# A state-space projection with weights stationary and 256 tokens moving

## The edit

x's chunk is made by `columns_unit`: a 128 x 128 block of the weights is stationary and all 256 tokens move, so the sums stand with channels in partitions. rstd, which was one factor per partition, becomes a factor per column: at the start VectorE scales the identity by it, TensorE multiplies that by ones, and ScalarE copies the row spread over all partitions (`rstd_row`, later `x_rstd_row`). VectorE multiplies the sums by it from PSUM into `x_cols` and frees acc[0] at once; the convolution reads `x_cols` instead of PSUM. ScalarE's `x_proj` and the eight transposes of a group are gone.

```diff
+        rstd_diag = at("rstd_diag", 193, [P, TT, P])
+        rstd_row = at("rstd_row", 205, [P, T])
...
-        x_proj = at("x_proj", 187, [P, TT, CW])
+        x_cols = at("x_cols", 187, [P, CT, T])
+        x_rstd_row = at("x_rstd_row", 175, [P, T])
...
+                        nc.scalar.activation(rstd_row[:], side[:, 1, 0:T], ACT.Copy).then_inc(cols_ready, 1)
...
+            nc.scalar.activation(x_rstd_row[:], rstd_row[:], ACT.Copy).then_inc(acs_ready, 1)
...
-                chunk_done()
-                for t in range(TT):
-                    last = nc.scalar.activation(x_proj[:, t], acc[0][:, t], ACT.Copy, scale=x_rstd[:, t:t + 1])
-                last.then_inc(x_rows_ready, 1)
...
-                        act.wait_ge(x_T, g + 1)
+                        act.wait_ge(x_cols_ready, g + 1)
                         for n in range(CT):
-                            last = conv_first_taps(sums(0)[:, n], g * CT, conv_x[:, n], n)
+                            last = conv_first_taps(x_cols[:, n], g * CT, conv_x[:, n], n)
...
+                        for t in range(TT):
+                            last = nc.vector.tensor_scalar(rstd_diag[:, t], ident, x_rstd[:, t:t + 1], None, ALU.mult)
+                        last.then_inc(lam_sums, 1)
...
+                if head:
+                    dve.wait_ge(acs_ready, 3)
+
+                dve.wait_ge(mm_done, unit.now(-LEAD))
+                nc.vector.tensor_tensor(x_cols[:], sums(0), x_rstd_row[:].unsqueeze(1).broadcast_to([P, CT, T]), ALU.mult).then_inc(x_cols_ready, 1)
+                dve.wait_ge(x_cols_ready, g + 1)
+                nc.vector.sem_inc(acc_free[0], 1)
...
-                    last = conv_other_taps(sums(0)[:, n], g * CT, conv_x[:, n], n, back)
+                    last = conv_other_taps(x_cols[:, n], g * CT, conv_x[:, n], n, back)
...
-                    if u == 2:
-
-                        dve.wait_ge(conv_done, g + 1)
-                        nc.vector.sem_inc(acc_free[0], 1)
...
+            def columns_unit(p, k0, first, last):
+
+                r = unit.slot % RING
+                pe.wait_ge(lo_ready, unit.step())
+                for kk in range(UK):
+                    for n in range(CT):
+                        cut = slice(n * P, (n + 1) * P)
+                        for m, (w, a) in enumerate(((w_hi, h_hi), (w_hi, h_lo), (w_lo, h_hi))):
+                            done = nc.tensor.matmul(acc[p][:, n // 2, n % 2 * T:(n % 2 + 1) * T], w[:, r, kk, cut], a[:, k0 + kk],
+                                                    start=first and kk == m == n % 2 == 0, stop=last and kk == UK - 1 and m == 2,
+                                                    skip_group_check=True)
+                done.then_inc(mm_done, 1)
...
+            def rstd_rows():
+                pe.wait_ge(lam_sums, 3)
+                for t in range(TT):
+                    last = nc.tensor.matmul(side[:, 1, t * P:(t + 1) * P], ones[:], rstd_diag[:, t], start=True, stop=True)
+                last.then_inc(rows_T, 1)
...
-                        pe.wait_ge(x_rows_ready, g + 1)
-                        for n in range(CT):
-                            for t in range(TT):
-                                at_col = (n % 2) * T + t * P
-                                last = transpose(acc[0][:, n // 2, at_col:at_col + P], x_proj[:, t, n * P:(n + 1) * P])
-                        last.then_inc(x_T, 1)
...
-            chunk(0, h_hi, h_lo)
+            chunk_of_columns(0)
             chunk(1, h_hi, h_lo, between=z_between(0, True))
             with repeat(pe, G - 1, [(unit, 2 * UPC), (pair, 1)]) as i:
-                chunk(0, h_hi, h_lo, between=tail_between(i))
+                chunk_of_columns(0, between=tail_between(i))
                 chunk(1, h_hi, h_lo, between=z_between(i + 1))
```

More of the change, by code:

```diff
@@ L341, in layer @@
         sq_read = sem("sq_read")
-        bc_rows_ready, bc_T, x_rows_ready, x_T = sem("bc_rows_ready"), sem("bc_T"), sem("x_rows_ready"), sem("x_T")
+        bc_T, x_cols_ready = sem("bc_T"), sem("x_cols_ready")
         bc_first, bc_conv, bc_ready = sem("bc_first"), sem("bc_conv"), sem("bc_ready")
@@ L775, in chunk_squares @@
                                              ACT.Copy).then_inc(cols_ready, 1)
+                    if second and u == UPC - 1:
+                        act.wait_ge(rows_T, 2)
+                        act.wait_ge(norms_in, 3 * 16)
+                        nc.scalar.activation(rstd_row[:], side[:, 1, 0:T], ACT.Copy).then_inc(cols_ready, 1)
                 chunk_done()
@@ L1336, in qk_chunk @@
                         mask_and_vectors()
+                    if second and u == LEAD + 1:
+                        dve.wait_ge(rstd_ready, TT)
+                        for t in range(TT):
+                            last = nc.vector.tensor_scalar(rstd_diag[:, t], ident, x_rstd[:, t:t + 1], None, ALU.mult)
+                        last.then_inc(lam_sums, 1)
                     if second and u == UPC - 1:
@@ L2246, in chunk, with chunk_of_columns @@
                     pair.step()
+            def columns_unit(p, k0, first, last):
[9 more added lines that the diff above has]
+                done.then_inc(mm_done, 1)
+            def chunk_of_columns(p, between=None):
+                pe.wait_ge(acc_free[p], pair.now(1))
+                for u in range(UPC):
+                    columns_unit(p, u * UK, u == 0, u == UPC - 1)
+                    if between is not None:
+                        between(u)
+                if p:
+                    pair.step()
             def transpose(out_at, in_):
@@ L2306, in vectors_between @@
                     vector_columns()
+                if u == 6:
+                    rstd_rows()
             pe.wait_ge(mix_ready, 1)
```

## The computation

```python
h = rms_norm(x, mix_norm_w[layer], NORM_EPS)                # 256 tokens, 2048 wide
proj = jnp.einsum('bsd,dn->bsn', h, w_in[layer])
z, xbc, dt_raw, q, k, v, g_ssm, g_att = jnp.split(proj, splits, axis=-1)
# mamba2_branch
xbc = jax.nn.silu(causal_depthwise_conv(xbc, conv_w, conv_b))   # 4 taps along the tokens
xs, Bm, Cm = jnp.split(xbc, [SSM_D_INNER, SSM_D_INNER + G * N], axis=-1)
...
y = ssd_chunked(xs, dt, A, Bm, Cm)                          # one chunk of 256 tokens, 8 groups of 8 heads
y = y + d_skip * xs
y = y * jax.nn.silu(z)
y = y * lax.rsqrt(jnp.mean(y * y, axis=-1, keepdims=True) + SUBLN_EPS)   # within a group
```

## Where the time went without the edit

| | |
|---|---|
| time, median of 3 (lowest, highest) | 2055.84 us (2054.61, 2057.56) |
| profiled execution: time, span | 2056.46 us, 2054.8 us |
| busy: PE, PEld, DVE, ACT, POOL | 2046.9, 1688.1, 1565.0, 1164.2, 170.3 us |
| chain that ended last: PE, DVE, DMA | 97%, 2%, 1% |
| TensorE clock granted, all 40 slices | 9 tenths or more of full speed |
| one state-space group, from a z chunk's transposes to the next group's | 51.4 us |

### Profiler output for the unedited kernel

The page is one execution under the profiler, slowest core; times in us unless marked ns, Lnnn a source line. Parts: engine busy times, 40 slices in busy tenths (PEclk is TensorE's granted clock), DMA queues, the critical chain, the costliest instruction groups (busy, mean ns, idle before and its releaser), DMA issues.

```text
span 2054.8 us, 27952 instructions
## 1 busy us (share of the span) xinstructions
PE 2046.9 (100%) x9530; PEld 1688.1 (82%) x9530; DVE 1565.0 (76%) x1860; ACT 1164.2 (57%) x1488; POOL 170.3 (8%) x195
## 2 busy tenths in 40 slices
PE   9999999999999999999999999999999999999999
PEld 8888877778888888888888888888888888887887
DVE  6777866665866777777767887898898889877866
ACT  5444655555556666666655454566666666645543
POOL 1121000000011222222100000000000000000000
PEclk9999999999999999999999999999999999999999
DMA  7656675554566665555565657598888888666574
GB/s 250 198 180 205 194 215 165 173 168 144 183 204 184 184 184 184 184 184 184 165 193 184 211 169 246 174 306 246 258 253 239 251 257 250 198 202 229 180 240 153
DMA packets 220627, 419.80 MB, mean 204 GB/s; under 512 B 16450, under 2 KB 22003, under 8 KB 220291
## 3 DMA queue, kind: packets, MB, share of 16 engines
q1 hardware_dynamic: 212162, 399.48, 61.1%
q0 software_dynamic: 7776, 18.94, 4.3%
q10 hardware_dynamic: 608, 0.34, 0.1%
HBM read 410.25 MB, written 4.26 MB: 202 GB/s over the span
## 4 chain that ended last, share of the span: by engine, by line
PE 97%; DVE 2%; DMA 1%; ACT 0%; issue 0%; SPq 0%; DVEq 0%; ACTq 0%
PE acc L2233 75%; PE side L2320 9%; PE acc L2320 6%; PE side L2249 3%; PE side L2534 1%; DVE w_lo L2025 1%; PE side L2389 1%; DMA w_raw<-in_w_ffn_down 1%; DVE w_raw L1940 0%; DMA x_row<-in_x 0%; PE side L2540 0%; PE acc L2249 0%; PE side L2463 0%; ACT w_hi L1205 0%; PE side L2404 0%
## 5 line engine op out<-in xcount | busy, mean ns | idle before, releaser
L1246 DVE TENSOR_TENSOR w_lo<-w_raw,w_hi 128x1024 fp32r<-128x1024 f32 x332 | 418.9, 1277 | 250.1 <-ACT w_hi L722 248.9
L722 ACT ACTIVATE w_hi<-w_raw 128x1024 fp32r<-128x1024 f32 x332 | 347.9, 1057 | 373.1 <-PE acc L2233 319.4
L2233 PE MATMUL acc<-w_hi,h_hi 128*128 128x512 f32 x1248 | 498.4, 399 | 0.2
L2233 PE MATMUL acc<-w_hi,h_lo 128*128 128x512 f32 x1248 | 487.2, 390 | 0.0
L2233 PE MATMUL acc<-w_lo,h_hi 128*128 128x512 f32 x1248 | 486.0, 389 | 0.0
L2233 PEld LDWEIGHTS acc<-w_hi,h_hi 128*128 128x128 f32 x1248 | 234.4, 188 | 51.0 <-issue 5.6
L2233 PEld LDWEIGHTS acc<-w_hi,h_lo 128*128 128x128 f32 x1248 | 234.2, 188 | 50.4
L2233 PEld LDWEIGHTS acc<-w_lo,h_hi 128*128 128x128 f32 x1248 | 234.7, 188 | 47.9 <-issue 1.9
L1919 DVE TENSOR_TENSOR w_lo<-w_raw,w_hi 128x1024 fp32r<-128x1024 f32 x136 | 165.3, 1222 | 38.0 <-ACT w_hi L1126 35.4
L1042 ACT ACTIVATE w_hi<-w_raw 128x1024 fp32r<-128x1024 f32 x110 | 116.4, 1060 | 116.1 <-PE acc L2233 71.5
L1126 ACT ACTIVATE w_hi<-w_raw 128x1024 fp32r<-128x1024 f32 x136 | 142.9, 1057 | 66.4 <-PE acc L2233 50.9
(11 more groups left out here) (434 smaller groups left out, 3458.6 us busy)
## 6 DMA issues: line engine op xcount, KB each, us to landing
w_raw<-in_w_in SPq DMA_DIRECT2D x320, 512.0 KB, 4.3
w_raw<-in_w_ffn_down SPq DMA_DIRECT2D x88, 512.0 KB, 4.9
w_raw<-in_w_ffn_gate SPq DMA_DIRECT2D x68, 512.0 KB, 4.5
w_raw<-in_w_ffn_up SPq DMA_DIRECT2D x68, 512.0 KB, 5.3
w_raw<-in_w_ssm_proj SPq DMA_DIRECT2D x64, 512.0 KB, 4.4
side_raw<-in_w_ffn_up SPq DMA_DIRECT2D x40, 512.0 KB, 4.6
w_raw<-in_w_attn_proj SPq DMA_DIRECT2D x32, 512.0 KB, 3.7
w_raw<-in_w_out SPq DMA_DIRECT2D x32, 512.0 KB, 4.8
```

What stands on the lines that cost most here:

```text
L722: nc.scalar.activation(w_hi[:, r], w_raw[:, n % RING], ACT.Copy).then_inc(hi_ready, 1)
L1246: nc.vector.tensor_tensor(w_lo[:, r], w_raw[:, n % RING], w_hi[:, r].bitcast(F32), ALU.subtract).then_inc(lo_ready, 1)
L2233: done = nc.tensor.matmul(acc[p][:, t], a[:, k0 + kk, cut], w[:, r, kk], start=first and kk == n == 0, stop=last and kk == UK - 1 and n == ...
```

## Forecast, written ahead of the run

TensorE was taken to bound the kernel: -7.0 (transposes) + 0.9 (products) + 0.45 (rstd row) + 1.6 (y waits) + 0.5 (multiply) = -3.5 us, so 2052.3 us, between 2048.5 and 2060.

## Timing with the edit

New time over old: 1.0054, so slower.

The changed kernel takes 2067.76 us (median of 4, 2066.07 to 2069.71) against 2055.73 us for the kernel before: 12.0 us more, ratio 1.0054 with a 95% interval of 1.0041 to 1.0067. It is slower, and the time lies outside the range of the prediction.

The account below looks back on a forecast made before the run.

Parts of the forecast that it names:

- TensorE bounds the groups.: Where the change acts: TensorE is busy in practically all of each group's 51.4 us, so only its stream moves the end.
- The added multiply is covered by the lead of the split weights: 0.5 us.: VectorE's 1.2 us multiply ends the convolution's chain some 2 us later; following split-weight units have just enough lead; 0.5 us allowed.
- Waiting for the normed y costs 1.6 us, mostly in the first two groups.: TensorE's y transposes wait for VectorE's normed y: 0.9 us first group, 0.5 us second, later almost none; about 1.6 us.
- 256-column products cost 0.9 us more in all.: x's chunk on TensorE: 192 products every 114 ns take 21.9 us against 21.8 us; 0.9 us more over eight groups.
- The strongest way to end slower: x's chunk: 128-column loads don't quite hide, pairs every 120 ns, chunks cost 9.8 us more; 2061 us; slower overall 0.17.
- Eight transposes gone are worth 7.0 us.: TensorE, each group: removing eight transposes of x saves 0.88 us, 7.0 us over eight groups.

## Looking back

### Why the prediction was wrong

The main cause of the 12 us is a loop through VectorE that the change made longer than TensorE's own work: 52.8 us a group against 51.7. In each group the normed y must come back to TensorE, the convolution follows on VectorE behind a multiply that is new, then the rest of the group, whose late weight splits delay the next tail, GpSimd's mask additions and the next normed y. With that multiply taken off VectorE (ScalarE copying x's sums, rstd left out) the kernel took 2060.1 us instead of 2067.8: 7.7 of the 12 us. The other part is that the products of 256 moving columns cost more than half a wide one.

**TensorE bounds the groups.** True of the kernel before, and no longer after. With the old wide products put back into the changed kernel, TensorE had about 1.2 us less work in every group, and the kernel still took 2066.4 us; the distance between groups stayed at 52.8 us. With half of each weight load left out, which also shortened TensorE's work, it took 2067.7 us. In the kernel before TensorE was busy all the time at 51.4 us a group, and that hid that the loop of the others was only a little shorter: with the multiply off VectorE and wide products, TensorE waited for y again in three groups, at 50.9 us a group.

**The added multiply is covered by the lead of the split weights: 0.5 us.** This is the step that failed: the multiply cost 7.7 us, about half of the 15.5 us between the forecast and the measurement (the other half is the mis-sized products below). The prediction had the convolution's chain end some 2 us later, which is what the trace shows, and compared that delay with the slack of the next weight units. The slack was enough: in the groups of the changed kernel TensorE waited for a weight split once, 0.5 us at a weight load. The prediction did not follow the delay on to what else stands in VectorE's stream: the y columns (yT) behind the convolution, for which TensorE waited in seven groups (2.8 us in its list), and the next group's tail, which hands the delay round to the next normed y. A 1.2 us instruction and the handover behind it moved the convolution from 2.75 to 4.8 us after the normed y, in every group anew.

**Waiting for the normed y costs 1.6 us, mostly in the first two groups.** Almost none was forecast later, because y was ready there by the time it would be asked for. That took y's time from a trace in which the loop was shorter. In the changed kernel it is the other way round: the first group has 0.15 us of it in the list, the second and third none, and in each of the next four y comes about 0.6 us late (TensorE stood from 882.38 to 882.96 us in one), and with the wide products put back the listed waits for it were 6.7 us. That the list sums to 1.7 us, near the forecast, is luck: it is another wait, in other groups. How much y's link weighs shows when ScalarE does the y scaling: 2063.0 us, 4.8 us back.

**256-column products cost 0.9 us more in all.** Mis-sized: alone in the kernel before, they cost 8.75 us (2065.7 us), 1.18 us a group. (Worked out from 5.48 us for 48 dt products, the 0.9 would itself be 0.6.) They come every 120 ns; 114 ns had been taken from the dt products, which have as many moving columns but load 64 columns of weights and not 128. The strongest way to end slower named the distance, 120 ns, and the reason, a 128-column load that doesn't quite hide. The reason is borne out in part: with 64 columns loaded the 192 pairs of the first chunk took 21.94 us instead of 23.23, 114 ns each, and in later chunks the first four of eight units gained nearly as much. The last four still came every 120 ns, and why stays open. This way to end slower led to 2061 us, close to the 2060.1 us that the kernel took with the multiply off VectorE; it had no term for the loop. The Trainium skill's page "TensorE: Matmul & The Clock Gate", section "Back-to-back issue gap", has 262 cycles for 256 columns, by its figure an estimate of 109 ns at 2.4 GHz. The trace, at the full granted clock, has 114 ns for the dt products and 120 ns here, and the measurements decide.

**Eight transposes gone are worth 7.0 us.** This held where TensorE set the pace. With the multiply off VectorE, 51.40 us a group plus 1.18 for the pairs less 0.88 for the transposes is 51.70, and 51.68 us was measured. With wide products as well the kernel took 2053.5 us, faster than before by 0.17%, though with the rstd multiply left out: that is what the missing transposes left after the waits for y.

The two costs do not add. TensorE's work and the loop run side by side and the longer one counts: putting the wide products back alone gave 1.4 us, taking the multiply off VectorE alone 7.7 us, both 14.3 us.

### What to carry to other kernels

When work moves off the engine that is always busy, ask how long a group would take if that engine took no time; a second loop that is only slightly shorter is invisible in a page that says 100% busy, and it takes whatever the first gives up. Work put onto an engine with 25% idle time is not free if it stands ahead of an instruction that the next round depends on: follow it around until it meets itself, not only to the next buffer. And an experiment that undoes a cost while another binds as well shows only the difference of the two; undo both, singly and together.

### What the runs showed of the hardware

VectorE's scaling of 128 x 512 took 0.48 us by its median and up to 2.63 us where GpSimd's mask additions ran; a weight split, otherwise 1.21 us, took 2.60 us there, and 2.97 us in the kernel where ScalarE scales y. ScalarE's scaling of the same tile took 0.71 us, beside the same additions and without them. The Trainium skill's page "SBUF — State Buffer", section "Who interferes with whom", says that VectorE and GpSimd share a port pair, that such VectorE instructions contend for it, and that ScalarE never waits on anyone; the traces agree: VectorE's scaling went from 0.48 to 2.63 us, ScalarE's stayed at 0.71 us.

Products of 256 moving fp32r columns, at the full granted clock, came every 114 ns with the 64-column loads of dt's weights. With 128-column loads from the ring they came every 120 to 121 ns. With 64-column loads from the ring they came every 114 ns in the first x chunk (192 in 21.94 us), and in the last four units of the later ones every 120 ns (72 in 8.65 us).
